# A two-layer diffusion backbone: the end of attention, the norms, and the order of chunks and tokens are rearranged

## The diff under test

1. End of attention. The scaling of the attention output by the softmax denominator (`otok`) goes from VectorE to ScalarE. In layer 0 the steps of the convolution norm come two steps later, so that its square root stands behind the last exponential. The sums of squares are formed with tokens on partitions ([128, 4]); root and reciprocal are taken on that, and the result is spread back to [128, 512] in PSUM by scaling the identity matrix and multiplying by ones.
2. The norms (0,1), (1,0) and (1,1) use the same form; VectorE adds the squares in pairs, so TensorE sums 4 tiles instead of 8. Norm (1,0) has room for all 8 squares, and its sums run between the rows of the modulation.
3. Feed-forward pair. The second chunk of the feed-forward block is split ahead of the norm, and the first two chunks are multiplied together, the second three blocks behind the first.
4. Layer 1's input projection: the norm makes all latent units before the context units, and the chunk of keys and values, the one that needs the context, is the fourth instead of the third. Two splits are written between the units.
5. Last expert. `spot` is formed earlier, the high part of the next to last chunk is formed ahead of the evicted result of expert 6, and its low part between two steps of that eviction.
6. Half of the loads of layer 1's modulation strips wait for chunks of the output projection.

```diff
@@ gemm_pair (new; used for the first two chunks of the feed-forward block)
+        LAG = 3
+        def gemm_pair(pe, n0, w, ready):
+            for k in range(KT + LAG):
+                for c in range(2):
+                    kk = k - (LAG if c else 0)
+                    if not 0 <= kk < KT:
+                        continue
+                    s = (n0 + c) % 2
+                    if kk == 0:
+                        pe.wait_ge(sem("lo_done"), n0 + c + 1)
+                    if c == 0:
+                        pe.wait_ge(*ready(kk))
+                    for mt in range(2):
+                        a = kk * CW + mt * P
+                        last = product(pe, (wh[:, s, a:a + P], wl[:, s, a:a + P]), (xh[:, kk, 0:w], xl[:, kk, 0:w]),
+                                       ps[:, 2 * s + mt, 0:w], kk == 0, kk == KT - 1)
+                    if kk == KT - 1:
+                        last.then_inc(sem("gemm_done"), 1)
@@ the order of chunks and units in layer 1
-            return (6, 7, 8, 0, 2, 4, 1, 3, 5)[j]
+            return ((6, 7, 8, 0, 2, 4, 1, 3, 5), (6, 7, 0, 8, 2, 4, 1, 3, 5))[layer][j]
         def norm_unit(key, u):
+            if key == (1, 0):
+                return u % KT, u // KT
@@ the norms' sums
-                pe.matmul(ps[:, norm_bank(key), 0:w], ones, tmp[:, k % 2, 0:w], start=k == 0,
-                          stop=k == KT - 1).then_inc(sem("sq_used"), 1)
+            for b in range(w // P):
+                last = pe.matmul(ps[:, norm_bank(key), b:b + 1], pair_sum(key, p)[:, b * P:(b + 1) * P], ones[:, 0:1],
+                                 start=p == 0 and b == 0, stop=p == KT // 2 - 1 and b == w // P - 1,
+                                 skip_group_check=True)
+        def norm_spread(pe, key):
+            for b in range(w // P):
+                pe.wait_ge(sem("rstd"), rstd_count(q) + b + 2)
+                last = pe.matmul(ps[:, NORM_BANK, b * P:(b + 1) * P], ones, rstd[:, 0, b * P:(b + 1) * P], start=True,
+                                 stop=True)
@@ root_dve
-            dve.reciprocal(rstd[:, 0, 0:w], std[:, 0, 0:w]).then_inc(sem("rstd"), 1)
+            dve.reciprocal(std[:, 0, 8:8 + nb], std[:, 0, 0:nb]).then_inc(sem("rstd"), 1)
+            for b in range(nb):
+                dve.tensor_scalar(rstd[:, 0, b * P:(b + 1) * P], ident, std[:, 0, 8 + b:9 + b], None, ALU.mult).then_inc(
+                    sem("rstd"), 1)
@@ norm_dve
+                if key == (1, 0) and u == KT:
+                    split_lo(dve, first_chunk[1, "in"] + 1)
+                if key == (1, 0) and u == KT + 4:
+                    split_lo(dve, first_chunk[1, "in"] + 2)
@@ att_act (the same lines leave att_dve, with tensor_scalar)
+                p = (u - 7) // 2
+                if u % 2 and 0 <= p < len(us) // 2:
+                    for v in (2 * p, 2 * p + 1):
+                        act.activation(otok[:, b, hd * HD:(hd + 1) * HD], ps[:, 6, c:c + HD], ACT.Copy,
+                                       scale=rden[:, v:v + 1]).then_inc(sem("o"), 1)
@@ the end of attention
-            return u + -5 * CT // conv_rate(layer)
+            return u + -5 * CT // conv_rate(layer) - (2 if layer == 0 else 0)
-                act.activation(std[:, 0, 0:w], ps[:, NORM_BANK, 0:w], ACT.Sqrt, bias=eps,
+                act.activation(osq[:, 2, NBLK:NBLK + nb], ps[:, NORM_BANK, 0:nb], ACT.Sqrt, bias=eps,
@@ final_act and ye_dve
+            m_hi(act, q, EXPERTS - 1, EXPERTS - 1, MCH + 2)
             ye_act(act, q, EXPERTS - 2, gemms(q, EXPERTS, -(MCH - KT) - 1))
-            m_hi(act, q, EXPERTS - 1, EXPERTS - 1, MCH + 2)
+            m_hi(act, q, EXPERTS - 1, EXPERTS - 1, MCH + 3)
...
+            ye_dve(dve, q, last - 1, gemms(q, EXPERTS, -(MCH - KT) - 1),
+                   lambda: m_lo(dve, q, last, last, MCH + 2))
@@ after the output projection, on ScalarE and on VectorE, ahead of the norm's last sums
+                if layer == 0:
+                    split_hi(act, n + OUT_CH + 1)
...
+                if layer == 0:
+                    split_lo(dve, n + OUT_CH + 1)
+                norm_add(dve, (layer, 1), OUT_CH - 1)
```

More of the change, by code:

```diff
@@ L336, in gemm_first @@
             last.then_inc(sem("gemm_done"), 1)
+        LAG = 3
[16 more added lines that the diff above has]
+                        last.then_inc(sem("gemm_done"), 1)
         def normed(layer, norm):
+            if (layer, norm) == (1, 0):
+                return lambda k: (sem("xl"), 4 * KT + k + 1)
             return lambda k: (sem("xl"), 2 * KT * (2 * layer + norm) + 2 * k + 2)
@@ L432, in layer_1_load, with layer_1_strips @@
                 sem("strip_l1"), 16)
-        def layer_1_strips(pe):
-            pe.wait_ge(sem("strip_l1"), 16 * KT)
+        def layer_1_strips(pe, last_sum, spread):
             for k in range(KT):
+                pe.wait_ge(sem("strip_l1"), 16 * KT)
+                if k == 4:
+                    last_sum()
+                if k == 6:
+                    spread()
                 for b in range(4):
@@ L455, in mod_rows @@
             for v, (s, gi) in enumerate(sums(phase)):
+                if v == 2:
+                    for p in range(KT // 2):
+                        norm_pe(pe, (1, 0), p)
+                if v == 3:
+                    pe.wait_ge(sem("h_ffn"), 2 * KT)
+                    norm_spread(pe, (1, 0))
                 for half in range(2):
@@ L529, in norm_bank, with added, rstd_count, rstd_of @@
             return 0 if key == (1, 0) else NORM_BANK
+        def added(q, p):
+            return KT + KT // 2 * (q - 1) + p
+        def rstd_count(q):
+            return (0, 1, 2 + NBLK, 3 + 2 * NBLK)[q]
+        def rstd_of(key, s):
+            return rstd[:, 0, span(s)] if key == (0, 0) else ps[:, NORM_BANK, span(s)]
+        def square_of(key, k):
+            return sq8[:, k, 0:norm_w[key]] if key == (1, 0) else tmp[:, k % 2, 0:norm_w[key]]
+        def pair_sum(key, p):
+            if key == (1, 0):
+                return sq8[:, 2 * p, :]
+            return (std, rstd)[p % 2][:, 1, 0:norm_w[key]]
+        def norm_add(dve, key, p):
+            q = 2 * key[0] + key[1]
+            dve.wait_ge(sem("sq"), KT * q + 2 * p + 2)
+            if p >= 2:
+                dve.wait_ge(sem("sq_sum"), KT // 2 * (q - 1) + p - 1)
+            dve.tensor_tensor(pair_sum(key, p), square_of(key, 2 * p), square_of(key, 2 * p + 1), ALU.add).then_inc(
+                sem("sq_used"), 1)
         def norm_sq(act, key, k0=0, k1=KT):
@@ L570, in norm_act @@
                 meanwhile(act)
+            if key == (1, 0):
+                split_hi(act, first_chunk[1, "in"] + 1)
             for u in range(KT * w // SEQ):
                 k, s = norm_unit(key, u)
+                if key == (1, 0) and u == KT + 2:
+                    n = first_chunk[1, "in"]
+                    z_first(act)
+                    split_hi(act, n + 2)
                 act.wait_ge(sem("tn"), 2 * KT * q + u + 1)
@@ L593, in norm_dve @@
                 root_dve(dve, key)
-            dve.wait_ge(sem("rstd"), q + 1)
+            if key == (0, 0):
+                dve.wait_ge(sem("rstd"), 1)
+            else:
+                dve.wait_ge(sem("spread"), q)
             dve.wait_ge(sem("gain_out"), mods_at[key])
@@ L638, in qk_act @@
                 w = qk_w(layer, j)
-                act.wait_ge(sem(f"z{layer}"), j // 2 + 1)
+                if layer and j == 0:
+                    act.wait_ge(sem("xl"), 6 * KT)
+                act.wait_ge(sem(f"z{layer}"), KV_AT[layer] + 1 if j == QK - 1 else j // 2 + 1)
                 if j >= 2:
@@ L841, in att_dve @@
                     pt_copy(dve, layer, u - 2, dve.tensor_copy)
[L842 to L850, removed]
                 if u == 2 and layer:
@@ L903, in block_at, with turn_bank, cv_count @@
             return {0: 0, 1: 1, 3: 2}.get(v) if {0: 0, 1: 1, 3: 2}.get(v, n) < n - 1 else None
-        def turn_bank(b):
-            return 5 + 2 * (b % 2)
+        def turn_bank(layer, b):
+            return (5, 1)[b % 2] if layer == 0 else (5, 3 - 2 * (first_chunk[1, "out"] % 2))[b % 2]
+        def cv_count(layer):
+            return (1 + NBLK) * layer
         def own_norms_act(act, layer, u):
@@ L947, in own_norms_pe @@
                 pe.wait_ge(sem("cv_sq"), CT * layer + t + 1)
-                pe.matmul(ps[:, NORM_BANK, 0:w], ones, tmp[:, t % 2, 0:w], start=t == 0,
-                          stop=t == CT - 1).then_inc(sem("cv_ss"), 1)
+                for b in range(w // P):
+                    last = pe.matmul(ps[:, NORM_BANK, b:b + 1], tmp[:, t % 2, b * P:(b + 1) * P], ones[:, 0:1],
+                                     start=t == 0 and b == 0, stop=t == CT - 1 and b == w // P - 1,
+                                     skip_group_check=True)
+                last.then_inc(sem("cv_ss"), 1)
+            if v == ROOT_AT + 2:
+                for b in range(w // P):
+                    pe.wait_ge(sem("cv_rcp"), cv_count(layer) + b + 2)
```

(56 more changed lines are left out.)

91 lines of the change are left out of this document (56 added, 35 removed).

## What the kernel has to compute

```python
for layer in range(DEPTH):
    last = layer == DEPTH - 1
    xn = modulate(rmsnorm(h, norm1_g[layer]), sh1, sc1)
    xnc = modulate(rmsnorm(hc, norm1_g[layer]), mod_c[0], mod_c[1])
    bg, cg, hu, q, k, v = mixer_inputs(xn, w_in[layer], q_norm_g[layer], k_norm_g[layer])
    ...
    y_conv = short_gated_conv(bg, cg, hu, conv_w[layer])
    y_attn = window_attention(q, k, v, kc, vc, attn_sink[layer])
    y = merge_groups(y_conv, y_attn, g_conv, g_attn, w_out[layer])   # an rmsnorm on each half
    h = h + g1 * y
    ...
    xn2 = modulate(rmsnorm(h, norm2_g[layer]), sh2, sc2)
    h = h + g2 * channel_mixer(layer, xn2, ...)     # SwiGLU, then 8 experts, top 2
```

## Baseline

| what | before |
|---|---|
| median of 3 runs | 1271.9 us (1271.89 to 1274.14) |
| profiled execution, its time | 1272.6 us |
| its span | 1270.8 us |
| TensorE busy | 1191.4 us (94%) |
| VectorE busy | 819.0 us (64%) |
| ScalarE busy | 582.5 us (46%) |
| mean granted TensorE clock | 0.976 of full |
| chain of waits, share of TensorE / VectorE / ScalarE | 83% / 10% / 3% |

### Profiler output for the unedited kernel

One profiled execution on the slowest core, in us unless ns is written; L12 is line 12 of the kernel. 1 busy time (PEld: TensorE's weight loads), 2 busy tenths in 40 slices (PEclk: granted clock), 3 DMA queues, 4 the chain that ended last, 5 costly groups with the idle time before them and its releaser, 6 DMA issues.

```text
span 1270.8 us, 15491 instructions
## 1 busy us (share of the span) xinstructions
PE 1191.4 (94%) x5992; PEld 949.3 (75%) x5992; DVE 819.0 (64%) x954; ACT 582.5 (46%) x627; POOL 32.0 (3%) x64
## 2 busy tenths in 40 slices
PE   4899989799999999999997997889999999999996
PEld 2576655575888888888875875878888888888884
DVE  2736368727455544232236678578888988989895
ACT  3423247615222211222225446457676766767751
POOL 0000000100100000000000000000000000000000
PEclk8899999899999999999999999889999999999998
DMA  9764610281655453223232340449989989989970
GB/s 370 274 226 155 232 34 2 88 309 62 236 177 210 173 201 99 79 87 100 99 99 67 100 133 2 170 171 354 346 325 341 366 317 343 368 311 345 366 275 35
DMA packets 95687, 255.70 MB, mean 201 GB/s; under 512 B 6350, under 2 KB 55686, under 8 KB 91526
## 3 DMA queue, kind: packets, MB, share of 16 engines
q1 hardware_dynamic: 86224, 212.77, 46.6%
q0 software_dynamic: 8064, 41.95, 8.7%
q10 hardware_dynamic: 1334, 0.13, 0.1%
HBM read 253.77 MB, written 1.05 MB: 201 GB/s over the span
## 4 chain that ended last, share of the span: by engine, by line
PE 83%; DVE 10%; ACT 3%; issue 1%; DMA 1%; ACTq 0%; DVEq 0%
PE ps L309 24%; PE ps L311 24%; PE ps L310 24%; PE ps L1240 1%; PE ps L738 1%; DMA router<-in_moe_router_dram 1%; PE ps L581 1%; PE ps L420 1%; DVE tmp L602 1%; DVE wl L282 1%; PE ps L771 1%; PE ps L755 1%; DVE xl L607 1%; DVE mwl L1224 1%; DVE mx L821 1%
## 5 line engine op out<-in xcount | busy, mean ns | idle before, releaser
L1224 DVE TENSOR_TENSOR mwl<-mraw,mwh 128x2816 fp32r<-128x2816 f32 (+1 forms) x96 | 294.5, 3088 | 33.0 <-ACT mwh L1217 32.9
L309 PE MATMUL ps<-xh,wh 128*128 128x512 f32 (+1 forms) x768 | 287.3, 374 | 19.3 <-DVE xl L607 7.9
L310 PE MATMUL ps<-xl,wh 128*128 128x512 f32 (+1 forms) x768 | 281.3, 366 | 0.0
L311 PE MATMUL ps<-xh,wl 128*128 128x512 f32 (+1 forms) x768 | 281.2, 366 | 0.0
L1217 ACT ACTIVATE mwh<-mraw 128x2816 fp32r<-128x2816 f32 (+1 forms) x96 | 245.9, 2561 | 71.7 <-PE ps L311 71.7
L282 DVE TENSOR_TENSOR wl<-raw,wh 128x2048 fp32r<-128x2048 f32 x59 | 135.1, 2290 | 186.7 <-ACT wh L276 186.5
L309 PEld LDWEIGHTS ps<-xh,wh 128*128 128x128 f32 x768 | 147.3, 192 | 56.1 <-issue 17.2
L276 ACT ACTIVATE wh<-raw 128x2048 fp32r<-128x2048 f32 x59 | 112.5, 1908 | 114.9 <-PE ps L311 95.5
L311 PEld LDWEIGHTS ps<-xh,wl 128*128 128x128 f32 x768 | 147.1, 192 | 23.3
L310 PEld LDWEIGHTS ps<-xl,wh 128*128 128x128 f32 x768 | 147.4, 192 | 22.7 <-issue 0.7
L309 PE MATMUL ps<-mwh,xg_h 128*128 128x512 f32 (+1 forms) x384 | 144.8, 377 | 1.6 <-DVE hg L1467 1.6
(11 more groups left out here) (237 smaller groups left out, 1388.5 us busy)
## 6 DMA issues: line engine op xcount, KB each, us to landing
mraw<-in_moe_w_dram SPq DMA_DIRECT2D x128, 704.0 KB, 6.4
raw<-in_ffn_w_dram SPq DMA_DIRECT2D x33, 1024.0 KB, 5.3
mraw<-in_moe_w_dram SPq DMA_DIRECT2D x24, 1024.0 KB, 6.4
mraw<-in_moe_w_dram SPq DMA_DIRECT2D x40, 512.0 KB, 7.6
strip_w<-in_w_ada_dram POOLq DMA_DIRECT2D x19, 1024.0 KB, 6.9
raw<-in_w_in_dram SPq DMA_DIRECT2D x18, 1024.0 KB, 5.5
ada<-in_w_ada_dram POOLq DMA_DIRECT2D x32, 512.0 KB, 5.3
raw<-in_w_out_dram SPq DMA_DIRECT2D x8, 1024.0 KB, 5.3
```

The costliest lines, as they stand in the source:

```text
L309: pe.matmul(out_ap, lh, rh, start=first, stop=False)
L310: pe.matmul(out_ap, lh, rl, start=False, stop=False)
L311: return pe.matmul(out_ap, ll, rh, start=False, stop=last)
L1224: dve.tensor_tensor(mwl[:, m_slot(c), 0:n], mraw[:, m_slot(c), 0:n], mwh[:, c % 3, 0:n], ALU.subtract).then_inc(sem("mlo"), 1)
```

## Forecast, written ahead of the run

TensorE, busy 94% of the span, was taken to bound the long stretches, with gains where the chain of waits leaves it. Terms summed to 24.5 us, less 2 us for new waits, giving 1249 us, range 1241 to 1261 us.

## On the chip

Faster: a run takes 0.72% less time than it did.

The changed kernel took 1262.9 us, the median of four runs (1261.66 to 1265.15), against 1271.9 us for the kernel before (1270.42 to 1274.14) on the same chip. The ratio is 0.9928, with a 95% interval from 0.9914 to 0.9941: 9 us faster, where 23 us had been forecast and 1261 us was the upper end of the range.

The account below looks back on a forecast made before the run.

Parts of the forecast that it names:

- End of layer 0's attention: Table loads before the last exponentials go and full-width reciprocals shrink: 5 us, 3 more over both attentions, 1 at layer 1's end.
- Norm (0,1): Start hardly moves despite a smaller reciprocal; the gap behind it, where the chunk waits for a 2.30 us split, goes: 4 us.
- Norm (1,0): Largest term, 8 us: sums mostly overlap, the reciprocal shrinks, the first chunk waits for 8 units instead of 16.
- Norm (1,1): Layer 1's second norm was to give 0.5 us.
- Last expert: The 2.75 us high part behind the eviction, with its low part behind that, moves ahead of it: 3 us.
- The way to slower: 48 attention scalings on ScalarE, 24 pairs each delaying exponentials 1.2 us, would cost 29 us, giving 1278 us; slower: 0.03.

## Review

### Why the prediction was right in its direction and wrong in its size

The forecast was 1249 us (1241 to 1261), from 24.5 us of gains less 2 us for new waits; the time was 1262.9 us. The direction was right. Both sides of that sum failed: the traces show 17.0 us won in five stretches and 9.0 us lost in four others. The main cause of the small gain is these losses. They lie where work that the change shrank had covered a late load, or where work that it moved came to stand ahead of something TensorE needs, and the two large new holes (3.78 and 3.07 us) were each followed by TensorE at half its clock. Both are shown by a run each: with one high part put back ahead of the squares the kernel took 1257.3 us, and with 8 MB of strip loads held behind the last output weights 1257.1 us. With both it took 1255.0 us, and with one small sum moved as well 1249.7 us (these last two beside 1273.3 us for the kernel before).

- **End of layer 0's attention, forecast 5 us, with 3 us for both attentions and 1 us at layer 1's end.** Layer 0's attention with its first output chunk gained 2.0 us, layer 1's attention 0.0, the output projection behind it 1.6. Layer 1's attention is short of a gain partly by the execution: the same code took 40.8 to 41.8 us in later traces, 0.9 to 1.9 less than the 42.7 here and before. The scores of the last pair of units come 49.0 us after the first scores instead of 51.3, so the bulk gave its 2.3 us; the end gave nothing net. Of three table loads of 1.28 us there (at 223.29, 225.47 and 239.62 us before) one is left, and it still stands in front of a copy that TensorE needs (a wait of 2.58 us), and the granted clock from 224 to 231 us is 0.53, against 0.76 before. The loads were worth removing: with the square root back in front of the exponentials the kernel took 1267.3 us. The failed step is to subtract the removed durations as if nothing else held TensorE there, and to hold the clock as given; what bounded the stretch instead was not tested further.
- **Output projection of layer 0, not in the forecast at all.** It lost 1.9 us. The last weight chunk lands 24.77 us after its issue, beside 8 MB of other loads. It was as late before, but wide sums of squares on TensorE and a wait of 1.38 us filled the time; after the change it is a hole of 3.78 us, and 3 us at 0.50 of the clock behind it make that chunk's products 1.5 us longer. Held behind the chunk, the other loads let it land in 7.0 us, and this part of the kernel took 34.6 us instead of 39.9 (38.0 before).
- **Norm (0,1), forecast 4 us from the early split, with the norm's start unmoved.** The start was 0.4 us later, and the feed-forward stretch gained 2.7 us. The mechanism is right and the term was too large; TensorE's wait in front of the second chunk was 1.83 us in the trace of before, and that wait was the price to take, not the 4 us of the split, the first part of which ran while the first chunk was multiplied. (The rest of the 2.7 us: the products of the two chunks took 22.6 us as a pair, and 23.4 us one after the other.)
- **Norm (1,0), forecast 8 us.** Net 2.9 us: the input projection gained 5.1, but its start lost 2.2. The step that failed is that the sums overlap and the root comes earlier. The root comes 9.5 us after the last feed-forward product, against 7.6 us before. By the chain of waits TensorE first multiplies two modulation rows (3.56 us), then the first sum; VectorE's third addition of squares waits 2.57 us for that sum, and the last residual, its square, the last addition and the last sum follow one another behind it. The squares have room for all eight, so this wait is written into the code and not needed by its buffers; no run took it out. The spread then waits in TensorE's program order behind two more modulation rows, which take 3.51 us at half clock. (The forecast's 5.54 us for eight sums was the row of six of them; all eight kept TensorE busy for 7.6 us.) Also, a split of 2.3 us was written ahead of the last two latent units' low parts, and TensorE waits 2.02 us for them. Multiplying two modulation rows ahead of the last sum took the start from 15.0 to 13.2 us, under the 14.3 of before; the step from 16.5 to 15.0 came without any edit of this norm.
- **Norm (1,1), forecast 0.5 us better.** It lost 4.5 us, the largest loss. A high part of the first expert weights that ScalarE had formed ahead of two squares now stands behind them; VectorE's low part of 3.09 us follows it, and the last residual, which TensorE waits for, starts 2.9 us after its product has ended. With the high part ahead again this part took 17.1 us instead of 22.3 (17.8 before). The forecast looked at the arithmetic of this norm and not at what moved past what.
- **Last expert, forecast 3 us.** It gained 5.6 us; this reordering alone, on the kernel before, took 1266.9 us against 1272.1. The waits were sized rightly (3.1 us less); the half-clock stretch behind them was left out.
- **The way to slower**, ScalarE holding up the exponentials with 48 scalings, did not come: ScalarE is busy 37.75 us of 50 between 170 and 220 us, against 33.06 before, and the scores come earlier.

### What to carry to other kernels

Before removing work from TensorE or moving it on another engine, ask what it covers: a late load, another engine's lag, a place in program order. A hole is to be priced with its wait and with the half-clock stretch behind it: here closing holes of 3.78 and 3.07 us shortened their stretches by 5.3 and 5.2 us. When several repairs are made at once, cut both traces at the same events and list what each stretch gained or lost; the losses show up at once, and undoing one instruction's place is then a cheap test. A difference of 1 to 2 us in one stretch of one trace needs a second trace: with the same code two of the stretches here varied by that much.

### What was not expected of the hardware

- A stretch of one-column matmuls (128x1, a full weight load for each) counts as busy, yet the granted clock fell in or behind it: it was 0.52 over 17 us in the run with layer 0's square root put back in front of the last exponentials, and 0.58 from 667 to 674 us in the changed kernel, with one wait of 1.12 us. With wider matmuls (128x512) put in place of that wait it stayed at 1.00. Whether the narrow matmuls or the short waits beside them bring it down was not parted.
- The same eight one-column matmuls took 1.87 us at a granted clock of 0.50 and 1.05 us at 1.00.
- The same code had stretches at half clock of different length in different executions: behind the sums of norm (1,0) the granted clock was 0.50 for about twice as long in the changed kernel's trace as in three others with that code, and the start of layer 1 took 16.5 and 15.0 us.
